# Output projection, its norms and the MLP's first block, worked by token quarters and overlapped

**Trace summary.** The page is one execution under the profiler, slowest core; times in us unless marked ns, Lnnn a source line. Parts: engine busy times, 40 slices in busy tenths (PEclk is TensorE's granted clock), DMA queues, the critical chain, the costliest instruction groups (busy, mean ns, idle before and its releaser), DMA issues.

```text
span 2144.4 us, 33425 instructions
## 1 busy us (share of the span) xinstructions
PE 2007.3 (94%) x12955; PEld 1950.6 (91%) x12955; DVE 952.8 (44%) x1952; ACT 599.5 (28%) x1124; POOL 907.9 (42%) x518
## 2 busy tenths in 40 slices
PE   5799999999999999999899989769999989999995
PEld 3799999999999999999789989569999989999994
DVE  6602552055403551155657752888667640011127
ACT  4411220122012210122036422634444442211110
POOL 4553223323333233333512223759777754443313
PEclk8899999999999999999879999889999999999997
DMA  3221331123211331133634341113332352222402
GB/s 138 69 80 40 138 127 57 48 87 132 101 40 65 129 126 50 40 108 133 230 117 142 111 144 49 79 42 117 119 119 80 109 184 91 82 98 99 158 30 79
DMA packets 73045, 214.01 MB, mean 100 GB/s; under 512 B 7352, under 2 KB 22968, under 8 KB 72296
## 3 DMA queue, kind: packets, MB, share of 16 engines
q1 hardware_dynamic: 66560, 188.28, 25.7%
q10 hardware_dynamic: 6376, 24.14, 2.9%
HBM read 158.73 MB, written 53.66 MB: 99 GB/s over the span
## 4 chain that ended last, share of the span: by engine, by line
PE 82%; DVE 10%; issue 3%; ACT 2%; DMA 2%; POOL 1%; SPq 0%; DVEq 0%; ACTq 0%; POOLq 0%
PE bank L741 73%; DVE acc L1421 2%; PE bank L869 1%; PE bank L872 1%; DVE x_in L1421 1%; PE bank L1038 1%; DMA f_raw<-d_f 1%; PE bank L861 1%; PE bank L824 1%; PE bank L867 1%; PE bank L908 1%; DMA x_in<-xT 1%; DVE bA_lo L1780 0%; POOL x_in L697 0%; PE bank L941 0%
## 5 line engine op out<-in xcount | busy, mean ns | idle before, releaser
L741 PE MATMUL bank<-h_hi,w_hi 128*128 128x344 f32 x1752 | 577.7, 330 | 24.6 <-DVE h_lo L1436 14.7
L741 PE MATMUL bank<-h_lo,w_hi 128*128 128x344 f32 x1752 | 563.5, 322 | 0.0
L741 PE MATMUL bank<-h_hi,w_lo 128*128 128x344 f32 x1752 | 561.4, 320 | 0.0
L613 POOL TENSOR_TENSOR w_hi<-w_raw,ones 128x1024 fp32r<-128x1024 f32 x90 | 170.5, 1894 | 750.2 <-PE bank L741 737.5
L741 PEld LDWEIGHTS bank<-h_hi,w_hi 128*128 128x128 f32 x1752 | 332.4, 190 | 30.6 <-DVE h_lo L1436 15.3
L741 PEld LDWEIGHTS bank<-h_hi,w_lo 128*128 128x128 f32 x1752 | 332.3, 190 | 1.1
L741 PEld LDWEIGHTS bank<-h_lo,w_hi 128*128 128x128 f32 x1752 | 332.1, 190 | 0.0
L615 POOL TENSOR_TENSOR w_lo<-w_raw,w_hi 128x1024 fp32r<-128x1024 f32 x90 | 217.4, 2415 | 7.1
L1846 DVE TENSOR_TENSOR acc<-acc,bank 128x344 f32<-128x344 f32 x72 | 36.9, 512 | 309.0 <-PE bank L741 309.0
L741 PE MATMUL bank<-f_hi,w_hi 128*128 128x344 f32 x384 | 125.2, 326 | 5.8 <-ACT acc L1068 5.1
L1421 DVE SCALAR_TENSOR_TENSOR c_t<-c_t,rstd 128x258 f32<-128x258 f32 x128 | 126.2, 1027 | 0.0
(11 more groups left out here) (413 smaller groups left out, 4859.2 us busy)
## 6 DMA issues: line engine op xcount, KB each, us to landing
w_raw<-w_stream SPq DMA_DIRECT2D x105, 512.0 KB, 3.6
d_side<-side_t ACTq DMA_DIRECT2D x32, 516.0 KB, 2.6
f_raw<-d_f SPq DMA_DIRECT2D x24, 516.0 KB, 4.6
gates<-d_side SPq DMA_DIRECT2D x24, 344.0 KB, 4.5
d_f<-sq SPq DMA_DIRECT2D x16, 516.0 KB, 3.7
dC<-stC SPq DMA_DIRECT2D x32, 256.0 KB, 3.6
qkb<-d_qk SPq DMA_DIRECT2D x32, 256.0 KB, 3.9
o_C_s<-dC SPq DMA_DIRECT2D x32, 256.0 KB, 2.0
```

The costliest lines, as they stand in the source:

```text
L613: pool.tensor_tensor(w_hi[:, slot, :], w_raw[:, slot, :], ones[:, 0:1].to_broadcast([P, 1024]), ALU.mult).then_inc(s_hi_made, 1)
L741: last = pe.matmul(out, st, mv, start=i == 0, stop=i == n - 1)
```

**Timings so far.**

| | us |
|---|---|
| median of 3 runs (2143.3 to 2149.75) | 2145.19 |
| profiled execution, its own time | 2146.56 |
| its span in the profile | 2144.4 |
| TensorE matmul busy | 2007.3 (94%) |
| TensorE weight load busy | 1950.6 (91%) |
| VectorE busy | 952.8 (44%) |
| GpSimd busy | 907.9 (42%) |
| ScalarE busy | 599.5 (28%) |

**Reference program.**

```python
def rmsnorm(x, g):
    xf = x.astype(jnp.float32)
    y = xf * lax.rsqrt(jnp.mean(xf * xf, axis=-1, keepdims=True) + EPS)
    return (y * g.astype(jnp.float32)).astype(x.dtype)
...
    merged = (gates[:, :, 0] * (y_pool @ w_br_pool) + gates[:, :, 1] * (y_mlstm @ w_br_mlstm)
              + gates[:, :, 2] * (y_x @ w_br_xattn))
    x = x + rmsnorm(merged @ w_out, g_post_mix)

    h2 = rmsnorm(x, g_pre_mlp)
    f = jnp.square(jax.nn.relu(h2 @ w_ff1)) @ w_ff2
    x = x + rmsnorm(f, g_post_mlp)
```

**Patch.** The 1032 tokens are four quarters of 258 columns. The set s = 0 is quarters 0 and 2, the set s = 1 is quarters 1 and 3; the MLP's tiles with index s need the tokens of set s alone. The output projection now runs all 8 slabs for set 0 and then all 8 again for set 1 (32 tiles of 258 columns, three banks in turn), so the slabs are loaded and split twice; ScalarE makes their high parts from the third slab on and GpSimd the low parts. Post norm, x1, its norm and the MLP's sums of set 0 are issued among the takes of set 1's tiles. Block 0 of the MLP runs its seven tiles of s = 0 first and then those of s = 1, and the norm work of set 1 is issued among the combining of the first seven. The post norm's gain moves into the take of the bank, so its scaling is a plain multiplication with an operand in PSUM; sums of squares are made on VectorE in PSUM banks. Tiles bA, bD, w_pairB and c_t are gone: their contents lie in h_hi, h_lo, acc and x_r. The first pair of MLP weights is loaded during the projection, odd pairs by two transfers into acc. Some semaphores are merged with no effect on order. In the MLP's second product the takes of the first two units come after two more steps of ScalarE.

```diff
+        qt = [slice(Q4 * q, Q4 * (q + 1)) for q in range(4)]
...
+        b_hi = [[b_room(h_hi, p, s) for s in range(2)] for p in range(4)] + [[bC_hi[:, :, qt[s]] for s in range(2)]]\
+            + [[x_r[:, 0:4, qt[2 * e + s]] for s in range(2)] for e in range(2)]
+        b_lo = [[b_room(h_lo, p, s) for s in range(2)] for p in range(4)] + [[bC_lo[:, :, qt[s]] for s in range(2)]]\
+            + [[x_r[:, 4:8, qt[2 * e + s]] for s in range(2)] for e in range(2)]
+        b_sum = [[b_room(f0_raw, p, s) for s in range(2)] for p in range(4)] + [[bC_raw[:, :, qt[s]] for s in range(2)]]\
+            + [[x_in[:, 4:8, qt[2 * e + s]] for s in range(2)] for e in range(2)]
+
...
+        def tile_of(t):
+            return (0, t % 7, t // 7) if t < 14 else (t // 14, t % 14 // 2, t % 2)
+
+        def tile(i, p, s):
+            return 7 * s + p if i == 0 else 14 * i + 2 * p + s
+
+        def tile_bank(t):
...
+            def out_slab(e):
+                sp.wait_ge(s_slab_split, SLAB_OUT + e - 1)
+                sp.dma_start(w_raw[:, (SLAB_OUT + e) % 2, :], w_stream[SLAB_OUT + e % 8])\
+                    .then_inc(s_slab_loaded[(SLAB_OUT + e) % 2], 16)
...
+            for e, q in enumerate((0, 2, 1, 3)):
+                sp.dma_start(x_in[:, :, qt[q]], xT[:, :, qt[q]]).then_inc(s_x2_loaded, 16)
+                out_slab(5 + e)
+            for e in range(9, OUT_SLABS):
...
+            def out_lo(e):
...
+                slot = (SLAB_OUT + e) % 2
+                pool.tensor_tensor(w_lo[:, slot, :], w_raw[:, slot, :], w_hi[:, slot, :].bitcast(F32), ALU.subtract)\
...
+            def x1_add(s, h, ks):
+                q = qt[2 * h + s]
+                for k in ks:
+                    pool.wait_ge(s_z_scaled, 8 * (2 * s + h) + k + 1)
+                    pool.tensor_tensor(x_in[:, k, q], x_in[:, k, q], acc[:, k, q], ALU.add).then_inc(s_x1_ready, 1)
+            out_lo(2)
+            out_lo(3)
+            wc_sum(0)
+            out_lo(4)
+            wc_sum(2)
+            out_lo(5)
+            wc_sum(3)
+            out_lo(6)
+            out_lo(7)
+            out_lo(8)
+            wc_lo(0)
+            wc_lo(1)
+            out_lo(9)
+            wc_lo(2)
+            wc_lo(3)
+            out_lo(10)
+            pool.wait_ge(s_x2_loaded, 64)
+            x1_add(0, 0, range(8))
+            x1_add(0, 1, range(4))
+            out_lo(11)
+            x1_add(0, 1, range(4, 8))
+            for e in range(12, OUT_SLABS):
+                out_lo(e)
+            wc_sum(5)
+            wc_lo(4)
+            wc_lo(5)
+            wc_sum(6)
+            wc_lo(6)
+            for h in range(2):
+                x1_add(1, h, range(8))
+            wc_sum(7)
+            for n in range(7, 7 * PAIRS):
                 wc_sum(n + 1)
                 wc_lo(n)
 
...
+            def z_product(c):
+                s, j, h = c // 16, c % 16 // 2, c % 2
+                if h == 0:
+                    pe.wait_ge(s_slab_split, SLAB_OUT + c // 2 + 1)
+                if c < 2:
+                    pe.wait_ge(s_merged_lo, 22 + 2 * c)
+                if c < 3:
+                    pe.wait_ge(s_group_free[c], UNIT_OUT)
+                else:
+                    pe.wait_ge(s_z_taken, c - 2)
+                q = qt[2 * h + s]
+                product(bank[c % 3][:, 0:Q4], [(a, b, h_hi[:, k, q], h_lo[:, k, q])
+                                               for k, (a, b) in enumerate(w_blocks((SLAB_OUT + c // 2) % 2, KD, P, 0))])\
+                    .then_inc(s_z_tile, 1)
+
...
+            def z_mean(s, h):
+                pe.wait_ge(s_z_sum, 14 * s + 13 + h)
+                if s:
+                    pe.wait_ge(s_x1_std, 2)
+                pe.matmul(b_mean[h][:, 0:Q4], ones[:, :], z_sum[h], start=True, stop=True).then_inc(s_z_ssq, 1)
+
+            for c in range(32):
+                z_product(c)
+                if c == 16:
+                    z_mean(0, 0)
+                    z_mean(0, 1)
+                if c == 26:
+                    for h in range(2):
+                        pe.wait_ge(s_x1_sum, 7 * (h + 1))
+                        pe.matmul(b_mean[h][:, 0:Q4], ones[:, :], z_sum[h], start=True, stop=True).then_inc(s_x1_ssq, 1)
+
+            for t in range(14 * PAIRS):
+                i, p, s = tile_of(t)
+                n = 7 * i + p
+                pe.wait_ge(s_wc_lo, n + 1)
+                if i == 0:
+                    pe.wait_ge(s_b_lo, 7 * s + p + 1)
+                before = tile_before(t)
+                if before is not None:
+                    copied, stepped = tile_read(before)
+                    if copied:
+                        pe.wait_ge(s_c_copied, copied)
+                    if stepped:
+                        pe.wait_ge(s_c_step, stepped)
+                elif tile_bank(t) < 3:
+                    pe.wait_ge(s_z_taken, (31, 32, 30)[tile_bank(t)])
+                elif tile_bank(t) in (4, 5):
+                    pe.wait_ge(s_z_sum, 23 + tile_bank(t))
+                else:
+                    pe.wait_ge(s_x1_std, 4)
+                    pe.wait_ge(s_z_scaled, 32)
+                product(bank[tile_bank(t)][:, 0:Q4],
+                        [(ring_hi[n % RING][:, k * P:(k + 1) * P], ring_lo[n % RING][:, k * P:(k + 1) * P],
+                          b_hi[p][s][:, k, :], b_lo[p][s][:, k, :]) for k in range(4)]).then_inc(s_tile, 1)
+                if t == 0:
+                    z_mean(1, 0)
...
 
             def ff2_group(u, g, bank_of=None):
                 c, slot = u // 8, u % 4
                 group(g, UNIT_FF + u, [(w2_hi[slot][:, k * P:(k + 1) * P], w2_lo[slot][:, k * P:(k + 1) * P],
-                                        f_hi[c % 2][:, k, tok[g]], f_lo[c % 2][:, k, tok[g]]) for k in range(KD)], True, bank_of)
+                                        f_hi[c % 2][:, k, tok[g]], f_lo[c % 2][:, k, tok[g]]) for k in range(KD)], True, bank_of, u == 2)
             for k in range(KD):
                 pe.wait_ge((s_f_row_lo, s_f_row_lo_dve)[k % 2], k // 2 + 1)
```

The ScalarE and VectorE sides:

```diff
+            def z_take(c):
+                s, j, h = c // 16, c % 16 // 2, c % 2
+                act.wait_ge(s_z_tile, c + 1)
+                z = bank[c % 3][:, 0:Q4]
...
+                    square = z_sq[m % 4]
+                act.activation(square, z, ACT.Square).then_inc(s_z_taken, 1)
+
+            def out_hi(e):
+                slot = (SLAB_OUT + e) % 2
+                act.wait_ge(s_slab_loaded[slot], 16 * ((SLAB_OUT + e) // 2 + 1))
+                if e == 2:
+                    act.wait_ge(s_slab_split, SLAB_OUT + 2)
+                act.wait_ge(s_z_tile, 2 * e - 2)
+                act.activation(w_hi[:, slot, :], w_raw[:, slot, :], ACT.Copy).then_inc(s_hi_made, 1)
 
...
+            def x1_take(s, h, ks):
+                c = 2 * s + h
+                q = qt[2 * h + s]
+                for k in ks:
...
-                        src = b_sum[p][:, :, sub[s]]
-                    act.activation(b_hi[p][:, :, sub[s]], src, ACT.Copy).then_inc(s_b_hi, 1)
-
-            c1, c4, c5, d_t = ([c_t[:, 2 * q + s, :] for s in range(2)] for q in range(4))
...
+            for c in range(16):
+                z_take(c)
+                if c % 2:
+                    out_hi(c // 2 + 2)
+                if c in (11, 13):
+                    wc_high(c - 11)
+                    wc_high(c - 10)
+            z_take(16)
+            z_root(0, 0)
+            z_root(0, 1)
+            z_take(17)
+            out_hi(10)
+            x1_take(0, 0, range(4))
+            z_take(18)
+            x1_take(0, 0, range(4, 8))
+            z_take(19)
+            out_hi(11)
+            x1_take(0, 1, range(4))
+            z_take(20)
+            x1_take(0, 1, range(4, 8))
+            x1_store(0)
+            z_take(21)
+            out_hi(12)
+            z_take(22)
+            z_take(23)
+            out_hi(13)
+            b_high(0, 0)
+            z_take(24)
+            b_high(0, 1)
+            z_take(25)
+            out_hi(14)
+            b_high(0, 2)
+            z_take(26)
+            b_high(0, 3)
+            z_take(27)
+            out_hi(15)
+            x1_root(0, 0)
+            x1_root(0, 1)
+            z_take(28)
+            b_high(0, 4)
+            z_take(29)
+            b_high(0, 5)
+            b_high(0, 6)
+            wc_high(4)
+            z_take(30)
+            z_take(31)
+            wc_high(5)
+            copy_c(0, 0, 0)
+            z_root(1, 0)
+            z_root(1, 1)
+            copy_c(0, 1, 0)
+            wc_high(6)
+            copy_c(0, 2, 0)
+            x1_take(1, 0, range(8))
+            x1_take(1, 1, range(8))
+            x1_store(1)
+            b_high(1, 0)
+            b_high(1, 1)
+            x1_root(1, 0)
+            x1_root(1, 1)
+            make_f(0, 3, 0)
+            make_f(0, 4, 0)
+            wc_high(7)
+            for p in (2, 3, 4):
...
+            def z_add(c):
+                s, j, h = c // 16, c % 16 // 2, c % 2
+                m = 14 * s + 2 * (j - 1) + h
```

(213 more changed lines are left out.)

377 lines of the change are left out of this document (165 added, 212 removed).

**Effect.** Faster: a run takes 1.3% less time than it did.

| | before | after |
|---|---|---|
| median of 4 runs, us | 2144.24 (2140.98 to 2149.75) | 2116.77 (2114.53 to 2120.3) |
| profiled span, us | 2144.4 | 2112.4 |
| TensorE matmul busy, us | 2007.3 | 1989.2 |
| VectorE busy, us | 952.8 | 933.0 |
| ScalarE busy, us | 599.5 | 619.6 |

The ratio after to before is 0.9867, with a 95% interval of 0.9853 to 0.988: 27.5 us faster.

A forecast was written before the change was run, and what follows sets the result against it. The prediction took a serial chain through the other engines, not TensorE, as the bound around the change. Its sum was 2145 - 65 + 2 + 8 + 1 + 30 + 2 = 2123 us, with a range of 2107 to 2139.

The forecast's parts named there:

- a serial chain through the other engines: Around the change, this chain and not TensorE bounds the kernel; TensorE is fed without gaps only 99.5 us after the projection.
- TensorE's loss at 65 us: Between projection and full MLP flow: of 99.5 us, 34 are useful work, about 65 lost to norms and sums.
- some 290 MLP matmuls: MLP block 0: some 290 matmuls done in the 99.5 us before full flow, 34 us of useful work.
- +10 for narrower matmuls and late weights or takes: Projection: +2 for 768 matmuls of 258 columns instead of 576 of 344, +8 for late slabs and takes.
- +1 for a late start: Projection's first tiles: they wait for later tokens of the merge, +1 us.
- the forecast added up 46: Projection's second half, 45 us: about 46 us of VectorE work for set 0's norms and sums.
- The reason that the prediction gave for the late slabs: Projection's second half: GpSimd puts twelve x1 additions, about 0.86 us each, ahead of a slab's low part.
- full flow comes 50 us after the projection: Set 1's chain ends about 50 us after the projection; fourteen tiles fill 20, 30 stay lost, plus 2 for lower clock.
- statistics and first scaling: Start of set 1's chain, behind the projection: 5 us.
- The sixteen additions: Set 1's chain, after statistics and first scaling: sixteen additions take 14 us.
- The sums, high and low parts: End of set 1's chain: low parts 1230 ns each, mixed with block 0's combining on VectorE, ending about 50 us after projection.
- The rival: VectorE and GpSimd delay nearly every second-half tile; weight ring unrefilled after block 0, 25 us more each: about 2165; slower 0.07.

**Why the prediction was right, and where its steps were off.**

**Main cause.** The kernel became faster because the norms, x1 and MLP sums of half of the tokens run on VectorE, ScalarE and GpSimd while TensorE projects the other half. With the same operations, but set 0's work done before TensorE starts on set 1, the kernel took 2148.17 us, 1.0015 times the kernel before, where the changed kernel took 2116.77 and is at 0.9867. TensorE did 9 matmuls in 40 us in that gap. So this overlap is worth 32 us, its own stalls taken off, and the cheaper operations, with everything else of the change but this overlap, don't make the kernel faster. The second cover, the first seven MLP tiles under set 1's norms, is worth 18 us: with these tiles held back until set 1's sums were ready the kernel took 2135.74 us. These figures are what the changed kernel loses when one thing is taken out of it; they don't add up to the 27.5 us by which it beats the kernel before.

**The bound.** The prediction said that a serial chain through the other engines bounds this stretch, and put TensorE's loss at 65 us. That is nearly what the trace holds, but by two errors that cancel. It took 1345.6 us, where the chain leaves TensorE, for the end of the projection; the chain leaves with the first token group's sums, and the projection's matmuls go on to 1354.3 us, 8.7 us later. And it took some 290 MLP matmuls as done before full flow, where there are 20 tiles or 240, 28.4 us; with the 48 matmuls of the projection that come after 1345.6 they make 288. 99.5 less 8.7 less 28.4 is 62.4 us. A chain names what ended last, not when an engine's stage ends.

**The projection's price.** Forecast was +10 for narrower matmuls and late weights or takes, +1 for a late start; measured is +13.0 (93.5 to 106.5 us). The columns cost 1.6 us (576 matmuls at 155 ns, 768 at 118), the two late low parts of weight slabs 6.1. The late start didn't come: TensorE waited 5.1 us ahead of its first tile, and 5.2 before. The missing term is the clock. TensorE worked at half clock, 1.2 GHz, for 3.5 us of the projection before, all at its start, behind the wait of 5.2 us. After, it did for 5.9 us at the start and for 6.2 more between 1327.1 and 1333.9 us; the clock fell there 0.6 us before the wait of 3.7 us ended. That is 8.6 us more at half rate, which cost 4.3. The three make 12.0 of the 13.0 us. A part of it is chance: in three edits of the changed kernel, whose first tile waits 5.1 us as well, the start had 3.3 to 3.8 us at half clock and not 5.9. VectorE was busy for 39.7 us between 1308 and 1363 us, where the forecast added up 46. The reason that the prediction gave for the late slabs, x1 additions of GpSimd ahead of a low part, is right for the first: with ScalarE's high part made earlier, GpSimd's low part still came late and TensorE waited 3.3 us. For the second it was ScalarE's order: the same edit brought that wait from 2.4 to 0.9 us. The kernel with that edit took 2119.07 us (ratio 0.9882, interval 0.9858 to 0.9905, against 0.9867), so a gain from the 1.9 us less of waiting isn't seen; its trace is 0.9 us shorter up to the second product, as TensorE then waited longer for set 1's sums.

**Set 1's chain.** Forecast was that full flow comes 50 us after the projection, with 14 tiles of work in it, and 32 us lost. Measured: 43.3 us, 12 tiles, so 26.3 us lost. By steps: statistics and first scaling were put at 5 us, and GpSimd's additions to x began 8.1 us after the projection. The sixteen additions were put at 14 us and took 11.2: 0.77 us each in the trace, where 0.86 was scaled from 344 columns, and each began before the last had ended. The sums, high and low parts after them were put at some 31 us and took 24.0: this is the term that was sized most wrongly. VectorE began them at 1383.2 us, after 6.2 us of waiting for ScalarE's last block of x1, and from there it is VectorE's chain that sets the end: its sums, low parts and reciprocals followed one another with almost no idle time (19.86 of 20 us busy from 1390 to 1410 us).

```profile
1370.89 11.20 POOL L764 TENSOR_TENSOR x_in<-x_in,acc 128x258 f32<-128x258 f32 x16
```

```profile
1383.16 2.40 DVE L1988 TENSOR_TENSOR f_raw<-acc 128x1032 f32<-128x1032 f32 x2 [6.17 <-ACT acc L1431]
```

**The second product.** The prediction left it out; its earlier takes are worth 12.7 us of the changed kernel's time, good to some 5. Two effects stand in it. The kernel waits longer for its first rows and weights: TensorE waited 2.1 us for the second unit's low part before, 6.2 us after. The changed kernel holds the load of the first two rows until six tiles of the last MLP block are done, where it was two before; that this is the cause is argued from the code and wasn't isolated. And the takes of the second unit (ScalarE's copies that free TensorE's banks), which are moved ahead of the row that waits for its transfer, remove a wait of 5.1 us; with these takes put back the kernel took 2128.91 us, ratio 0.9926 against 0.9867. In the traces the second product is 3.9 us shorter than before with both effects and 5.6 longer with the first alone.

**The sum.** Stage by stage the traces give -62.4 + 13.0 + 26.3 us, and 1.0 in full flow, where the clock was at half for its first 2.9 us: -22.1 up to the second product, against the forecast of -22 for the whole. That the two agree so closely is luck: 2.6 us too much taken off, 2.0 too little charged for the projection, 5.7 too much for set 1's chain and 1.0 left out cancel. The second product gives -3.9 in the traces, and the runs give -27.5 in all. The forecast of 2123 us with 2107 to 2139 held 2116.8, and what was missing in it is the second product's part. The rival, that the takes in program order and a weight ring without refill cost 25 us each, didn't come about (twice 25 on 2123 is 2173 and not the 2165 that was given for it): the trace shows two late slabs of 6.1 us in all, and from 1410 us on 170 matmuls in 20 us with GpSimd at 19.40 of 20 us busy.

**What to carry to other kernels.**

Where every token needs a norm between two products, split the tokens and let TensorE work on one half while the others norm the other, even if the weights have to be read and split twice: loading the slabs twice and 32 tiles of 258 columns for 24 of 344 cost 13 us here, stalls and clock with them, and without the cover the kernel was 32 us slower. Price such a plan by the order of each in-order engine and count what its remaining chain costs, as that one, and not the removed stalls, sets the end. Then look at the next stage: an operation that frees a bank is best not put behind one that waits for a transfer.

**What the runs showed of the hardware.**

VectorE and GpSimd slow each other down. A sum of VectorE of 1032 elements with both inputs in SBUF took 1.2 us while GpSimd was idle, but just before two took 5.87 us, while GpSimd made two low parts, which took 5.71 us where a single one took 2.40 at 1314.07 us (start us, length us, engine, line, operation, count):

```profile
1337.37 5.87 DVE L1988 TENSOR_TENSOR f_raw<-acc 128x1032 f32<-128x1032 f32 x2
...
1344.64 1.22 DVE L1988 TENSOR_TENSOR f_raw<-acc 128x1032 f32<-128x1032 f32 x1
```

```profile
1336.44 5.71 POOL L757 TENSOR_TENSOR w_lo<-w_raw,w_hi 128x1024 fp32r<-128x1024 f32 x2 [6.03 <-ACT w_hi L1383]
```

The Trainium skill, "GPSIMD Engine Reference", section "Specifications", says that GpSimd shares its SBUF interfaces with VectorE and that VectorE's instructions with two SBUF inputs contend. By that rule the trace agrees: 2.9 us against 1.2 us. The scaling with one operand in PSUM took 416 to 425 ns for 258 columns, some of it while GpSimd was adding x1; no run compares the two forms of it.

A stall of a few microseconds in dense TensorE work was followed by half clock in some cases and not in others. In the projection of the changed kernel the clock fell 0.6 us before the wait of 3.7 us ended, and TensorE worked at half clock for 6.2 us; behind the wait of 2.4 us it stayed full. With two high parts made earlier, a wait of 3.3 us at the same slab was followed by full clock. In the kernel with set 0's work done first, the clock was at half for 41.0 us from 1315.2 on, and 5.6 us of them lay behind the gap, when TensorE was at work again.
